# Two stages of a transformer kernel on one Trainium2 core: summing the experts' rows with TensorE, and a wait for cleared memory put elsewhere

### Which function is being tuned?

```python
def mla_mixer(h_c, ...):                       # mixer C
    c_q, c_kv, k_rope = jnp.split(h_c, [256, 384], axis=-1)
    q = (rms_norm(c_q, q_norm_g) @ w_uq).reshape(B, T, 8, 64 + 32)
    kv = (rms_norm(c_kv, kv_norm_g) @ w_ukv).reshape(B, T, 8, 64 + 64)
    ...                                        # rotary, causal softmax, p @ v

# mixture of experts: every token has two of 32 experts
ys = lax.map(block_ffn, (rows, block_expert)).reshape(P, D) * row_w[:, None]
out = jnp.zeros((n_tok + 1, D)).at[row_tok].add(ys)[:n_tok]
...
x = layer_norm(2 ** 0.25 * x + y, ln2_g, ln2_b)     # y is out
...
h = rms_norm_2(x, gain) @ ev_w_in                   # second block begins
```

### What does the change do?

1. ACT and DVE no longer wait for "cleared" before stage C. They wait ahead of the first write to `qC` and `kC` (`turned_heads`). POOL waits at the head of its stage C and fills the spare partitions by two DMAs that read the cleared `rows_in`, in place of two memsets.
2. POOL reads `over_n` before the experts, not after its last store.
3. In combine, DVE makes nine 128x128 diagonals (ALPHA, and each block's two gates). PE adds ALPHA x and both weighted rows of a block in PSUM, by three float32 matmuls for each half of a row. ACT copies each half into `r2` and sums it. The block's mean, root and norm follow block by block, with the squares of the next norm between them on ACT.
4. `gb2` is loaded by SP, as soon as the experts are over.

```diff
@@ gpsimd_b, scalar_b, vector_b (the same line goes in all three)
-            g.wait_ge(*after("cleared"))
@@ gpsimd_c
             meet(g, "B")
-            g.memset(qC[C_QK:, :, :], 0.0).then_inc(*GPSIMD.up())
-            g.memset(kC[C_QK:, :, :], 0.0).then_inc(*GPSIMD.up("C", "zero"))
+            g.wait_ge(*after("cleared"))
+            spare = P - C_QK
+            for dst in (qC, kC):
+                g.dma_start(dst[C_QK:, :, :].rearrange("p h t -> p (h t)"),
+                            x_dram[0:spare * C_HEADS * T // D, :].rearrange("(p r) d -> p (r d)", p=spare)).then_inc(
+                                *ZERO_IN.up("C", "zero"))
@@ turned_heads of scalar_c; vector_c has the same for v
             def turned_heads(b):
+                a.wait_ge(*after("cleared"))
@@ gpsimd_moe
             meet(g, "route")
+            used = g.value_load(over_n[0:1, 0:1], min_val=0, max_val=N_OVER)
             gpsimd_experts(g, FIRST)
-            used = g.value_load(over_n[0:1, 0:1], min_val=0, max_val=N_OVER)
@@ combine
+        def sync_combine(sp):
+            sp.dma_start(gb2[:, :, :].rearrange("p a d -> p (a d)"), LN[:, 2 * D:4 * D].to_broadcast([P, 2 * D])).then_inc(
+                *GB2_IN.up("gb2"))
+        HALVES_OF_ROW = [(half, slice(half * 512, (half + 1) * 512)) for half in range(2)]
+        def tensor_combine(pe):
+            pe.wait_ge(*after("diagonals"))
+            sums = {(b, half): take(pe, ("n2", "rows", b, half), ("n2", "sum", b, half)) for b in range(NB) for half in range(2)}
+            for b in range(NB):
+                for half, c in HALVES_OF_ROW:
+                    pe.matmul(sums[b, half][:, :], diag_x[:, :], x[:, b, c], start=True, stop=False)
+            for b in range(NB):
+                for i, src in enumerate((y, rows0)):
+                    pe.wait_ge(*after("picked", i * NB + b))
+                    for half, c in HALVES_OF_ROW:
+                        ins = pe.matmul(sums[b, half][:, :], diag[:, i, b, :], src[:, b, c], start=False, stop=i == 1)
+                        if i:
+                            ins.then_inc(*TENSOR.up("n2", "rows", b, half))
@@ scalar_combine
-            scaled(0)
             scalar_early(a, "gq")
-            for b in range(1, NB):
-                scaled(b)
-            scalar_var(a, "n2", r2, mean2, var2, 0)
...
+            for b in range(NB):
+                for half, c in HALVES_OF_ROW:
+                    a.wait_ge(*after("n2", "rows", b, half))
+                    a.activation(r2[:, b, c], banks.of("n2", "rows", b, half)[:, :], ACT.Copy,
+                                 accum_out=sums2[:, b, half:half + 1]).then_inc(*SCALAR.up("n2", "sum", b, half))
+                own(a, SCALAR)
+                scalar_var(a, "n2", r2, mean2, var2, b)
+                scalar_norm_root(a, "n2", var2, b)
+                if b in (1, 2):
+                    scalar_rms_square(a, r_gq, b - 1, normed)
+                if b == 2:
+                    scalar_root(a, "r_gq 0", r_gq.ms[:, 0:2])
+            scalar_rms_xn(a, r_gq, 0)
+            scalar_rms_square(a, r_gq, 2, normed)
+            scalar_rms_square(a, r_gq, 3, normed)
+            scalar_root(a, "r_gq 1", r_gq.ms[:, 2:4])
+            scalar_rms_xn(a, r_gq, 2, part=1)
@@ vector_combine
+            v.tensor_scalar(diag_x[:, :], ident, ALPHA, None, ALU.mult).then_inc(*VECTOR.up())
+            for b in range(NB):
+                for i in range(2):
+                    v.tensor_scalar(diag[:, i, b, :], ident, gate[:, i, b:b + 1], None, ALU.mult).then_inc(*VECTOR.up("diagonals"))
             vector_early(v, "gq")
...
+            for b in range(NB):
+                mean(b)
+                vector_norm_root(v, "n2", var2, b)
+                norm(b)
+                if b == 2:
+                    vector_normal_first(v, r_gq)
@@ scalar_gq (the norm's steps now stand in scalar_combine)
-            scalar_normal(a, r_gq, lambda b: ("n2", "x", b, 0))
+            scalar_turn(a, r_gq.stage, KD, r_gq.dst, r_gq.gain)
```

More of the change, by code:

```diff
@@ L267, in build @@
         NEAR_IN, T5_IN = ([landing(f"{n}{i}") for i in range(2)] for n in ("near", "t5_"))
-        WR_IN, CLEAR = landing("w_route"), landing("cleared")
+        WR_IN, CLEAR, ZERO_IN, GB2_IN = landing("w_route"), landing("cleared"), landing("zero"), landing("gb2")
         SCATTER = [landing(f"scattered{i}") for i in range(8)]
@@ L1241, in scalar_b @@
             meet(a, "B")
-            a.wait_ge(*after("cleared"))
         def vector_b(v):
@@ L1256, in vector_b @@
             meet(v, "B")
-            v.wait_ge(*after("cleared"))
         mem = region()
@@ L1453, in turned_heads @@
             def turned_heads(b):
+                v.wait_ge(*after("cleared"))
                 for side, dst in enumerate((qC, kC)):
@@ L2006, in build @@
         rows0 = mem.tile("rows0", [P, NB, D])
-        sums2 = mem.tile("sums2", [P, NB, 1])
+        sums2 = mem.tile("sums2", [P, NB, 2])
         gb2 = mem.tile("gb2", [P, 2, D])
@@ L2010, in build @@
         table = mem.tile("table", [P, 1])
+        diag = mem.tile("diag", [P, 2, NB, P])
+        diag_x = mem.tile("diag_x", [P, P])
         mean2, var2 = stage2[:, 0:NB], stage2[:, NB:2 * NB]
@@ L2018, in gpsimd_combine @@
                                          bass.IndirectOffsetOnAxis(dest[:, i:i + 1], 0)).then_inc(*PICK[i].up("picked", i))
-            g.dma_start(gb2[:, :, :].rearrange("p a d -> p (a d)"), LN[:, 2 * D:4 * D].to_broadcast([P, 2 * D])).then_inc(
-                *GB_IN.up("gb2"))
+        def sync_combine(sp):
+            sp.dma_start(gb2[:, :, :].rearrange("p a d -> p (a d)"), LN[:, 2 * D:4 * D].to_broadcast([P, 2 * D])).then_inc(
+                *GB2_IN.up("gb2"))
+        HALVES_OF_ROW = [(half, slice(half * 512, (half + 1) * 512)) for half in range(2)]
@@ L2022, in scalar_combine @@
         def scalar_combine(a):
-            def scaled(b):
-                a.activation(r2[:, b, :], x[:, b, :], ACT.Copy, scale=ALPHA).then_inc(*SCALAR.up("scaled", b))
             a.activation(table[:, :], ones[:, 0:1], ACT.Sqrt).then_inc(*SCALAR.up())
-            scaled(0)
             scalar_early(a, "gq")
-            for b in range(1, NB):
-                scaled(b)
-            scalar_var(a, "n2", r2, mean2, var2, 0)
-            scalar_var(a, "n2", r2, mean2, var2, 1)
-            scalar_norm_root(a, "n2", var2, 0, 2)
@@ L2037, in vector_combine, with normed @@
+            scalar_rms_xn(a, r_gq, 0)
[3 more added lines that the diff above has]
+            scalar_rms_xn(a, r_gq, 2, part=1)
+        def normed(b):
+            return "n2", "x", b, 0
         def vector_combine(v):
+            v.tensor_scalar(diag_x[:, :], ident, ALPHA, None, ALU.mult).then_inc(*VECTOR.up())
+            for b in range(NB):
+                for i in range(2):
+                    v.tensor_scalar(diag[:, i, b, :], ident, gate[:, i, b:b + 1], None, ALU.mult).then_inc(*VECTOR.up("diagonals"))
@@ L2038, in vector_combine, with mean @@
             vector_early(v, "gq")
[L2040 to L2047, removed]
+            def mean(b):
+                v.wait_ge(*after("n2", "sum", b, 1))
+                v.tensor_scalar(mean2[:, b:b + 1], sums2[:, b, 0:1], sums2[:, b, 1:2], -1.0 / D, ALU.add, ALU.mult).then_inc(
+                    *VECTOR.up("n2", "mean", b))
@@ L2049, in norm @@
             def norm(b):
                 vector_norm(v, "n2", r2, mean2, var2, gb2[:, 0, :], gb2[:, 1, :], b)
[L2051 to L2055, removed]
-            v.wait_ge(*after("gb2"))
[L2057 to L2062, removed]
+            v.wait_ge(*after("gb2"))
@@ L3053, in sync_program @@
             sync_moe(sp)
+            sync_combine(sp)
             sync_second(sp)
@@ L3088, in tensor_program @@
             tensor_moe(pe)
+            tensor_combine(pe)
             tensor_gq(pe)
```

3 lines of the change are left out of this document (removed).

### What does the profiler show before the change?

How to read it: one execution, slowest core, us unless ns; L and a number is a source line. 1 busy time by engine, 2 the same in 40 slices (tenths; PEclk the granted TensorE clock), 3 DMA queues, 4 the chain that set the end, 5 groups by cost and what they waited for, 6 DMA issues and landing times.

```text
span 2521.1 us, 29041 instructions
## 1 busy us (share of the span) xinstructions
PE 2253.5 (89%) x11240; PEld 1803.0 (72%) x11240; DVE 1316.9 (52%) x2235; ACT 1085.8 (43%) x1746; POOL 176.0 (7%) x171
## 2 busy tenths in 40 slices
PE   7899797499894799989899999999998898999999
PEld 4788666355451678778778887877877687788787
DVE  1325354578775463475555553345447555555533
ACT  2424262277664345354443332245447445433322
POOL 2100100211111010210000001012000000000100
PEclk8899899699997899999999999999999999999999
DMA  7327411699996211102223222231110122233221
GB/s 229 126 94 175 105 68 74 271 344 382 380 385 250 69 34 34 67 17 101 67 67 100 93 92 100 100 130 46 63 51 1 67 101 67 67 100 101 100 91 77
DMA packets 137919, 308.23 MB, mean 122 GB/s; under 512 B 16643, under 2 KB 84227, under 8 KB 124815
## 3 DMA queue, kind: packets, MB, share of 16 engines
q1 hardware_dynamic: 118384, 242.32, 26.9%
q0 software_dynamic: 19392, 63.98, 8.4%
HBM read 275.25 MB, written 38.33 MB: 124 GB/s over the span
## 4 chain that ended last, share of the span: by engine, by line
PE 54%; DVE 8%; ACT 4%; issue 2%; DMA 0%; POOL 0%; DVEq 0%; POOLq 0%; ACTq 0%
PE bank L349 15%; PE bank L350 15%; PE bank L351 15%; PE bank L345 6%; PE bank L789 2%; PE bank L558 1%; ACT w_hi L512 1%; DVE w_lo L422 1%; DVE w_lo L519 1%; DVE prob_df L857 0%; ACT w_hi L417 0%; DMA rows<-rows_out,dest 0%; DVE prob_ml L2361 0%; DVE r L2044 0%; DVE o_df L891 0%
## 5 line engine op out<-in xcount | busy, mean ns | idle before, releaser
L422 DVE TENSOR_TENSOR w_lo<-raw,w_hi 128x2048 fp32r<-128x2048 f32 (+1 forms) x107 | 247.3, 2312 | 393.9 <-ACT w_hi L417 393.9
L417 ACT CAST w_hi<-raw 128x2048 fp32r<-128x2048 f32 (+1 forms) x107 | 202.6, 1894 | 406.1 <-PE bank L351 406.1
L349 PE MATMUL bank<-hT_hi,w_hi 128*128 128x512 f32 x888 | 349.2, 393 | 0.0
L350 PE MATMUL bank<-hT_lo,w_hi 128*128 128x512 f32 x888 | 348.0, 392 | 0.0
L351 PE MATMUL bank<-hT_hi,w_lo 128*128 128x512 f32 x888 | 347.6, 391 | 0.0
L349 PE MATMUL bank<-w_hi,hT_hi 128*128 128x512 f32 (+4 forms) x832 | 302.2, 363 | 11.4 <-DVE hT_lo L576 3.9
L351 PE MATMUL bank<-w_hi,hT_lo 128*128 128x512 f32 (+4 forms) x832 | 300.8, 362 | 0.0
L350 PE MATMUL bank<-w_lo,hT_hi 128*128 128x512 f32 (+4 forms) x832 | 300.4, 361 | 0.0
L349 PEld LDWEIGHTS bank<-hT_hi,w_hi 128*128 128x128 f32 x888 | 168.5, 190 | 36.6 <-issue 1.7
L351 PEld LDWEIGHTS bank<-hT_hi,w_lo 128*128 128x128 f32 x888 | 168.3, 189 | 35.6
L350 PEld LDWEIGHTS bank<-hT_lo,w_hi 128*128 128x128 f32 x888 | 168.3, 190 | 34.5
(11 more groups left out here) (596 smaller groups left out, 3774.0 us busy)
## 6 DMA issues: line engine op xcount, KB each, us to landing
gate_up<-in_w_experts SPq DMA_DIRECT2D x64, 1024.0 KB, 25.9
raw<-in_ffn_w_up SPq DMA_DIRECT2D x88, 512.0 KB, 4.4
down<-in_w_experts SPq DMA_DIRECT2D x32, 1024.0 KB, 27.8
raw<-in_ffn_w_down SPq DMA_DIRECT2D x22, 1024.0 KB, 4.7
rows_in<-qB POOLq DMA_DIRECT2D x1, 12032.0 KB, 64.2
raw<-in_ev_w_in SPq DMA_DIRECT2D x10, 1024.0 KB, 4.9
xg<-rows_in POOLq DMA_DIRECT2D x32, 256.0 KB, 8.7
rows_out<-yo POOLq DMA_DIRECT2D x32, 256.0 KB, 6.6
```

The lines of the kernel that those rows point to most:

```text
L349: pe.matmul(dst, w[0], m[0], start=start, stop=False)
L350: pe.matmul(dst, w[0], m[1], start=False, stop=False)
L417: a.copy(h.hi[:, 0:n], raws[i % N_RAW][:, 0:n]).then_inc(*SCALAR.up("w hi", i))
L422: v.tensor_tensor(h.lo[:, 0:n], raws[i % N_RAW][:, 0:n], h.hi[:, 0:n].bitcast(F32), ALU.subtract).then_inc(*VECTOR.up("w lo", i))
```

### How long did it take before?

| | us |
|---|---|
| median of three runs | 2522.74 |
| the profiled execution, its own time | 2522.87 |
| its span on the core | 2521.1 |
| PE busy | 2253.5 (89%) |
| DVE, ACT busy | 1316.9, 1085.8 |

### What was predicted before the run?

PE, the busiest engine, was taken to lose time in idle stretches in stage C and combine. From 2522.87 us, less 10.0 in stage C, plus 3.1 in combine, came 2515.97, say 2516.0 us; range 2511.5 to 2521.0.

### What happened to the run time?

Change in run time: -0.22%.

| | kernel before | changed kernel |
|---|---|---|
| median, 20 runs each | 2521.9 us | 2516.23 us |
| profiled execution, span | 2521.1 | 2513.3 |
| PE turns the latents | 294.75 | 284.36 |
| attention of mixer C starts | 326.32 | 314.14 |
| combine starts | 791.46 | 778.84 |

The ratio of the two is 0.9978, with a 95% interval of 0.997 to 0.9985: the changed kernel is faster by 5.7 us, or 0.22%. Forecast were 6.9 us.

The account below looks back on a forecast made before the run.

Parts of the forecast that it names:

- Stage C, the turn: Stage C: without the early wait, PE turns the latents at 285.2 us, 9.55 us earlier.
- the 286: Stage C: the prediction is wrong if the latents are held beyond 286 us.
- the known tail: Stage C: 4.26 us from DVE's copy of block 3 to PE's turn, set to PE's end at 280.95.
- The clock in stage C: Stage C: PE's shorter pause keeps more of the full clock; 0.5 us taken, between nothing and 2 us.
- The stall: Rival, end of stage C: issuing POOL's DMAs holds DVE, up to 3.2 us return, 2519.2 us; chance 0.13.
- The fill has room: Stage C: zero fill starts at 282.2, attention not before about 311; 29 us of room.
- the wait did not move: Denies a rival: zero fill comes late to the attention, stage C gives nothing, 2526.0 us; chance 0.04.
- Early `over_n`: Before the experts: POOL's early read makes combine start 0.8 us sooner.
- Combine: Combine: PE's sums and block by block norms cost 3.1 us net of the early read; bounds +1 to +5.
- block time: Combine: the chain around DVE and ACT from mean to norm takes 5.4 us a block.
- start to turn: Combine: from its start to PE's first turn 43.5 us, against 39.7 before.
- Cold PE: Rival, combine: PE's 24 matmuls run at half clock, 2525.4 us, or 2528.6 with DVE held too; chance 0.10.

Follow-up runs that it names:

- combine_only: Changed kernel with stage C put back as before (early waits for the clearing, memsets); ratio 1.0015 to the kernel before, 3.8 us slower.
- c_only: Kernel before with only the stage C change (waits for the clearing moved, zeros by DMA); ratio 0.9967, 8.3 us faster.
- old_wait_dma: Kernel before with only the zeros by DMA, its wait for the clearing still ahead of stage C; ratio 0.9993, not told from no change.
- memset_fill: Changed kernel with the two memsets in place of the DMAs; ratio 1.0003 to the kernel before, 6.3 us more than the changed kernel.
- x_between: Changed kernel with PE's matmuls on x of blocks 2 and 3 between the gated ones; ratio 0.9963 to the kernel before.
- root_first: Changed kernel with next mean before last norm, x matmuls of blocks 2 and 3 between gated ones, ACT's roots before next copies; ratio 0.996.
- warm_pe: Changed kernel with seven unread PE matmuls, five behind the last expert, two ahead of the diagonals; ratio 0.998 to the kernel before.

### Why the prediction held, point by point

**Stage C, the turn.** Forecast 285.2 us, profiled 284.36. Nine profiled kernels here have the waits moved and the zeros by DMA; in all, the tail from block 3's copy to PE's turn was 4.20 to 4.35 us, and the turn came between 282.15 and 286.92, at 284.8 on average. Two lie past the 286 that the prediction had set as a sign of being wrong (286.08 and 286.92); there PE's own product ended later, and the tail was the same 4.20 us. The step of setting the known tail to PE's end was right.

**The clock in stage C: a term that the runs do not bear out.** I took 0.5 us for an earlier return of the full clock. The changed kernel's own profile seems to show far more: its attention starts 12.2 us earlier, its turn 10.4. From turn to attention it took 29.78 us, where the kernel before took 31.57. But the other eight of the nine gave 29.68 to 32.58 us, and combine_only, with the stage C of before, 29.83. The gap differs by up to 2.9 us between kernels with the same code in this stretch, so a gain of the change cannot be read from it. Over the nine, attention started at 316.2 on average, 10.1 us ahead of the 326.32 before; 10.0 were forecast. But that agreement has another make-up than the sum had: the turn came 10.0 us earlier, for which 9.55 were forecast, and the stretch behind it gave 0.1, for which I had taken 0.5. The reason that I gave, a short pause that keeps more of the clock, fails too: c_only had the same pause of 4.31 us, and its granted clock was still 0.50 up to 293.8, 7.9 us behind its restart; old_wait_dma and combine_only had pauses of 12.95 and 15.60 us and were at 1.00 from 4 us behind theirs.

**The stall.** POOL's DMAs took 0.52 us each to issue, not the 2.13 us of the row I had the earlier trace rows, and the DVE operations beside them kept their 0.24 and 0.17 us. The rival was wrong as to the DMAs, and right that this tail is where a memset would hurt. Its price of 3.2 us was too low by half: memset_fill paid 6.35, since two operations are held, one after each memset. The Trainium skill's page "SBUF — State Buffer", section "Who interferes with whom", says that the loser of the shared port is blocked for the whole instruction. The ends of the held operations, 285.50 behind 285.47 and 288.98 behind 288.95, agree with that for memsets; for the issue of a DMA of this size the rows show no hold.

**The fill has room.** It was issued at 281.94, its two DMAs landed 5.7 and 7.6 us after their issue, and the attention at 314.14 waited for DVE (1.08 us, as before), so the wait did not move; c_only has the same 1.08 us:

```profile
314.14 0.91 PE L345 MATMUL bank<-kC,qC 128*128 128x128 f32 x6 [1.08 <-DVE kC L1459]
```

**Early `over_n`.** Forecast 0.8 us; 0.78 measured (1.32 to 0.54).

**Combine.** Diagonals 2.0 us (780.82 - 778.84 = 1.98), x 9.4 forecast and 9.77 measured (9.04 to 9.77 in the four profiles with all eight in a row out of idleness), mean of block 0 at +16.0 forecast and +16.02 measured, block time 5.4 against 5.31, block 3 behind block 2 by 7.4 against 7.38, start to turn 43.5 against 43.2. Cold PE was the rival on the other side: the clock came back within the eight matmuls, as rows 9 had it. How soon differs, though: four matmuls on x took 6.61, 6.70 and 5.15 us in three kernels with the same instructions up to there. The kernels with the changed combine gave 42.5 to 43.5 us, inside the bounds.

**Sum.** Forecast were 10.0 us from stage C and 3.1 lost in combine. By the ratios stage C alone brought 8.3 us (5.3 to 11.3), and the rest alone lost 3.8 (1.0 to 6.3). The net is 5.7 us, 1.2 short of the forecast; which term it is missing from, these intervals leave open. That 2516.0 us stands so near to the 2516.23 measured is in part luck: the forecast took its differences off 2522.87, one execution, 1.0 us above the median of twenty runs (2521.9), and that makes up for most of the 1.2. What the prediction did not ask is whether TensorE's sums need to cost anything: x_between took the 3.1 us back by the order of eight matmuls alone.

### What carries over to other kernels?

Moving a wait also moves what stands behind it: ask what will then run beside the path that sets the end. Here a memset that was half hidden would have landed on it whole, and the moved wait brought some 3 us with the memsets and 8.3 with the DMAs. When work moves to an idle engine, order it so that the first block comes out as early as possible, and check each in-order queue behind it for something ready that stands behind something late. And a term of a microsecond or two is not read from one profile against another: take stretches inside one trace, as the 4.2 us tail here, and compare several traces of the same code.

### What did the runs show that I had not expected?

- A DVE operation on 128x2 or 128x4 values lasted 3.32 and 3.43 us beside POOL memsets of 3.62 and 3.54 us, each up to the memset's end.
- POOL issued a DMA from DRAM to 32 partitions of 16 KB in 0.52 us, while the clearing DMA out of `qB` took 2.13 us.
- The granted clock came back at different times behind like pauses (7.14 and 7.87 us) and the same matmuls. In x_between PE restarted at 783.36 and the clock was full only from 789.3; in root_first it restarted at 781.53 and these are its windows:

```profile
781.50:783.50 2.00, 1.97 (x3) 0.96 (x4) 2.00 (x4) 0.32 (x1) 1.58 (x2) 0.50 1.04 406
783.50:785.50 2.00, 2.00 (x5) 0.92 (x4) 0.33 (x1) 0.00 (x0) 1.70 (x2) 0.75 0.93 283
785.50:787.50 2.00, 2.00 (x6) 0.88 (x5) 0.00 (x0) 0.00 (x0) 1.39 (x3) 1.00 0.97 351
```

- Unread matmuls ahead of a wait gained nothing in warm_pe, since the wait outlasted them: TensorE sat idle for 3.51 us, and its granted clock, 0.97 in the window from 780 to 782 us, was 0.50 in the next.
